# Two causal attentions in a fused three-layer model: scores issued behind the value product, and each tile's four query blocks taken from the widest to the narrowest

### What does this kernel compute?

```python
def diff_attention(x, w_qkv, w_o, lam_q1, lam_k1, lam_q2, lam_k2, subln_g, rel_bias, lambda_init):
    ...
    for i in range(S // Q_BLOCK):
        q0 = i * Q_BLOCK
        k_end = q0 + Q_BLOCK
        ...
        logits = jnp.einsum('bqhcd,bkhcd->bchqk', q[:, q0:k_end], k[:, :k_end]) + bias[None, None]
        logits = jnp.where(dist >= 0, logits, NEG_INF)
        p = jax.nn.softmax(logits, axis=-1)
        attn = p[:, 0] - lam * p[:, 1]
        outs.append(jnp.einsum('bhqk,bkhe->bqhe', attn, v[:, :k_end]))
    o = jnp.concatenate(outs, axis=1)
    o = rms_norm(o, subln_g, SUBLN_EPS) * (1.0 - lambda_init)
    return o.reshape(B, S, A_HEADS * 2 * A_HEAD_DIM).astype(x.dtype) @ w_o

def forgetting_attention(x, w_q, w_o, k, v, c):
    ...
        decay = c[:, :, q0:k_end, None] - c[:, :, None, :k_end]
        logits = jnp.einsum('bqhd,bkhd->bhqk', q[:, q0:k_end], k[:, :k_end]) + decay
        ...
        p = jax.nn.softmax(logits, axis=-1)
        outs.append(jnp.einsum('bhqk,bkhd->bqhd', p, v[:, :k_end]))
```

### Which lines change?

In `order2` the scores of unit u+2 (S) and their reduction and exponentials (M) move from the transposes of unit u to behind its value product (V), and W comes directly behind V. Two of the slabs go ahead of S(1) and M(1). The norm over a tile is cut into Y (ScalarE) and Z (VectorE); X moves two units earlier; the split's low half gets a token of its own, L. A tile's units are taken from 512 keys down to 128 (`qb = NB - 1 - u % NB`). The dummy matmuls remain only in units 24 and 25. Around the second attention, the whole query panel comes ahead of the forget-gate sums, and VectorE evicts the value panel ahead of the softplus steps. In the MLP loop VectorE evicts a panel ahead of the second half's taps. At the start ScalarE runs one dummy activation.

```diff
 def order2(names):
     project = "awo" if names[0] == "q2" else "bwo"
-    out = [("S", 0), ("S", 1), ("M", 0), ("D", 0)]
-    late = []
+    out, late = [("S", 0), ("M", 0), ("D", 0)], []
     for j in range(PAIRS):
         fill = [("slab", (n, j + 1), 0, h) for n in names for h in range(4)] if j < PAIRS - 1 else []
-        for n in range(9, len(fill) + 3, 2):
+        if j == 0:
+            out += fill[:2] + [("S", 1), ("M", 1)]
+            fill = fill[2:]
+        for n in range(9 - 2 * (j == 0), len(fill) + 3, 2):
             fill.insert(n, None)
         if j == PAIRS - 1:
             fill = [None] * 2 + [("slab", project, n, k) for k in range(3) for n in range(2)]
         for u in range(8 * j, 8 * j + 8):
-            if u < 31:
-                out.append(("M", u + 1))
-
-            out += [("W", u - 1)] * (u > 0 and names[0] == "q3") + [("T", u)]
-            if u < 30:
-                out.append(("S", u + 2))
-            out += [("W", u - 1)] * (u > 0 and names[0] != "q3")
+            done = u // NB - 1
+            out.append(("T", u))
             if u < 31:
                 out.append(("D", u + 1))
+            if u % NB == 0 and u and names[0] == "q2":
+                out.append(("Z", done))
+            if u > 24:
+                out.append(("L", u - 25))
             out += late
             late = []
-            done = (u - 5) // NB
-            if u % NB == 1 and u > NB and names[0] == "q2":
-                out.append(("Y", done))
             for part in ("V", "X"):
-                if part == "X" and u % NB == 2 and u > NB:
-                    out.append(("X", done))
                 if fill and (j < PAIRS - 1 or part == "X"):
                     t = fill.pop(0)
                     out += [t] * (t is not None)
                     if t is not None and t[1] != project and t[3] == len(K1024) - 1:
                         late = [("epi", t[1], t[2])]
                 if part == "V":
-                    out.append(("V", u))
+                    out += [("X", done)] * (u % NB == 0 and u > 0) + [("V", u), ("W", u)]
+                    if u % NB == NB - 1 and names[0] == "q2":
+                        out.append(("Y", u // NB))
+                    if u < 30:
+                        out += [("S", u + 2), ("M", u + 2)]
             if u in range(24, 31):
                 out.append(("O", u - 24))
-    return out + [("W", 31)] + [("Y", 7)] * (names[0] == "q2") + [("X", 7), ("O", 7)]
+    return out + [("Z", 7)] * (names[0] == "q2") + [("X", 7), ("O", 7), ("L", 7)]
...
-                    tile, qb = u // NB, u % NB
+                    tile, qb = u // NB, NB - 1 - u % NB
...
                         if fox:
                             pe.wait_ge(o2_read, 32 + 8 * (u + 1))
+                            pe.wait_ge(pT2_dve, min(NB * u + NB + 1, 32))
                         else:
                             pe.wait_ge(o2_normed, u + 1)
+                            pe.wait_ge(pT2_act, min(NB * u + NB + 1, 32))
...
-                            if u % (8 * (PAIRS - 1)) < 2:
+                            if fox and u == 0:
+                                pe.wait_ge(c_ready, 1)
+                            if u in (24, 25):
                                 keep_warm(WARM_UNIT, 2 + fox)
...
-            for k in range(3):
-                slab(("q3", 0), 0, k)
+            panel_mm(("q3", 0), 0)
...
-            slab(("q3", 0), 0, 3)
-            pe.wait_ge(c_ready, 1)
             attention(("q3", "k3", "v3"), 1)
...
+            act.wait_ge(warm_ready, 1)
+            A(std[:], rstd_bc[:, 0:NB], ACT.Copy).then_inc(table_ready, 1)
+            act.wait_ge(table_ready, 1)
...
                     taps(i, 0)
-                    taps(i, 1)
                     dve.wait_ge(fconv_tap, 88 * l + 8 * i + 4)
                     evict(i, 0, 1)
+                    taps(i, 1)
                     products(i)
...
             narrow_columns(fx, bfv[:], 2, BH)
+            qkv2(("v3", 0))
             step, q, a = softplus((fa, fe, fr, fz, fz2, fq), 18, 3)
...
-            qkv2(("v3", 0))
             qkv2(("q3", 0))
```

More of the change, by code:

```diff
@@ L431, in build @@
         x_in = [sem(f"x_in{n}") for n in range(4)]
-        warm_ready = sem("warm_ready")
+        warm_ready, table_ready = sem("warm_ready"), sem("table_ready")
         first_in, const_in = sem("first_in"), sem("const_in")
@@ L937, in scores @@
                 def scores(u):
-                    tile, qb = u // NB, u % NB
+                    tile, qb = u // NB, NB - 1 - u % NB
                     j, hh = tile // 2, tile % 2
                     width, q0 = (qb + 1) * P, qb * P
-                    if qb == 0 and hh == 0:
+                    if u % (2 * NB) == 0:
                         pe.wait_ge(evicted, 2 * (max(PAN[(names[0], j)], PAN[(names[1], j)]) + 1))
@@ L1348, in softmax_units @@
                     U = 32 * fox + u
-                    tile, qb = u // NB, u % NB
+                    tile, qb = u // NB, NB - 1 - u % NB
                     width = (qb + 1) * P
                     if kind == "M":
-                        if fox and qb == 0 and tile < 7:
+                        if fox and u % NB == 0 and tile < 7:
                             if tile:
@@ L2037, in softmax_units @@
                                                    ALU.mult, ALU.add).then_inc(r2_step, 1)
-                    elif kind == "O":
+                    elif kind == "L":
                         low(opA_lo[:, u, :], oT[:, u, :], None, opA_hi[:, u, :])
@@ L2050, in softmax_units @@
                             V.tensor_scalar(osb2[:, tile % 2, qb, :], AUX[:, 3, 0:P], st[:, 6:7], None, ALU.mult).then_inc(o2_read, 1)
-                    elif kind == "Y":
+                    elif kind == "Z":
                         dve.wait_ge(o2_std, u + 1)
```

### What does the profiler show before the change?

How to read it: one execution, slowest core, us unless ns; L and a number is a source line. 1 busy time by engine, 2 the same in 40 slices (tenths; PEclk the granted TensorE clock), 3 DMA queues, 4 the chain that set the end, 5 groups by cost and what they waited for, 6 DMA issues and landing times. The chain is left out here.

```text
span 2549.7 us, 37097 instructions
## 1 busy us (share of the span) xinstructions
PE 2484.7 (97%) x12731; PEld 2054.1 (81%) x12744; DVE 1314.8 (52%) x2044; ACT 748.1 (29%) x1396; POOL 1617.3 (63%) x1548
## 2 busy tenths in 40 slices
PE   9999999999999999999999899999989999999998
PEld 7888898888778888888787677888867777878886
DVE  8778675435226333302555468773173344787722
ACT  3564551011232111102244434331032222433300
POOL 8765666755447777776543368887653324778874
PEclk9999999999999999999999999999999999999999
DMA  5433434322224333332321123333222212333331
GB/s 163 128 101 92 114 100 133 97 71 71 67 66 124 96 98 95 96 98 83 105 65 58 50 83 93 97 95 100 78 85 71 71 59 66 84 90 98 95 99 62
DMA packets 235792, 229.22 MB, mean 90 GB/s; under 512 B 15809, under 2 KB 228289, under 8 KB 235673
## 3 DMA queue, kind: packets, MB, share of 16 engines
q1 hardware_dynamic: 212224, 204.72, 28.0%
q10 hardware_dynamic: 23448, 22.84, 3.0%
HBM read 225.29 MB, written 4.84 MB: 90 GB/s over the span
## 5 line engine op out<-in xcount | busy, mean ns | idle before, releaser
L594 POOL TENSOR_TENSOR wlo<-raw,whi 128x512 fp32r<-128x512 f32 x772 | 1056.7, 1369 | 64.5
L592 POOL TENSOR_SCALAR whi<-raw 128x512 fp32r<-128x512 f32 x772 | 562.4, 728 | 841.8 <-issue 446.9
L634 PE MATMUL PS<-opA_hi,whi 128*128 128x512 f32 x1872 | 745.0, 398 | 11.8 <-DVE fu L1935 4.3
L634 PE MATMUL PS<-opA_hi,wlo 128*128 128x512 f32 x1872 | 730.9, 390 | 0.0
L634 PE MATMUL PS<-opA_lo,whi 128*128 128x512 f32 x1872 | 730.3, 390 | 0.0
L634 PEld LDWEIGHTS PS<-opA_hi,whi 128*128 128x128 f32 x1872 | 352.6, 188 | 98.7 <-issue 14.9
L634 PEld LDWEIGHTS PS<-opA_hi,wlo 128*128 128x128 f32 x1872 | 352.1, 188 | 75.0
L634 PEld LDWEIGHTS PS<-opA_lo,whi 128*128 128x128 f32 x1872 | 352.8, 188 | 70.3 <-issue 1.2
L1945 DVE SCALAR_TENSOR_TENSOR facc<-fu,vec,facc 128x512 f32<-128x512 f32 x176 | 206.2, 1230 | 44.9 <-ACT facc L1330 44.6
L628 PE MATMUL PS<-whi,opA_hi 128*128 128x256 f32 x704 | 205.7, 292 | 0.0
L628 PE MATMUL PS<-wlo,opA_hi 128*128 128x256 f32 x704 | 198.9, 283 | 0.0
(11 more groups left out here) (306 smaller groups left out, 3310.7 us busy)
## 6 DMA issues: line engine op xcount, KB each, us to landing
raw<-in_w_in_dram SPq DMA_DIRECT2D x184, 256.0 KB, 2.8
raw<-in_ffn_w_in_dram SPq DMA_DIRECT2D x176, 256.0 KB, 2.7
raw<-in_ffn_w_out_dram SPq DMA_DIRECT2D x88, 256.0 KB, 2.8
raw<-in_a_w_qkv_dram SPq DMA_DIRECT2D x48, 256.0 KB, 2.7
raw<-in_w_ffn_gate_dram SPq DMA_DIRECT2D x44, 256.0 KB, 2.8
raw<-in_w_ffn_up_dram SPq DMA_DIRECT2D x44, 256.0 KB, 2.7
raw<-in_w_ffn_down_dram SPq DMA_DIRECT2D x44, 256.0 KB, 2.9
acs_row<-acs_dram ACTq DMA_DIRECT2D x16, 512.0 KB, 5.6
```

The costliest lines, as they stand in the source:

```text
L592: nc.gpsimd.tensor_scalar(whi[slot][:], raw[raw_slot][:], 1.0, 1.0, ALU.mult, ALU.mult).then_inc(w_high, 1)
L594: nc.gpsimd.tensor_tensor(wlo[slot][:], raw[raw_slot][:], whi[slot][:].bitcast(F32), ALU.subtract).then_inc(slab_split, 1)
L634: last = nc.tensor.matmul(psum_fm(key, panel, m), a, b[:, k, :], start=k + n == 0, stop=k == total - 1 and n == 2)
```

### How fast was the old version?

| what | value |
|---|---|
| median of 3 runs | 2551.06 us (2549.43 to 2551.54) |
| the profiled execution's own time | 2551.49 us |
| its span | 2549.7 us |
| TensorE busy | 2484.7 us, 97% |
| VectorE busy | 1314.8 us, 52% |
| ScalarE busy | 748.1 us, 29% |
| GpSimd busy | 1617.3 us, 63% |
| mean granted TensorE clock | 0.993 |
| first attention's score matmuls begin | at 1238.0 us |
| second attention's score matmuls begin | at 1899.4 us |

### What was predicted before the run?

The prediction took TensorE, busy 97% of the span, as the bound. Its terms, -7.2 - 5 - 2 - 8.8 - 5 + 8, gave -20 us, so about 2531 us, range 2518 to 2546.

### What happened to the run time?

New time over old: 1.0051, so slower.

| kernel | median, us | range | ratio to before, 95% interval |
|---|---|---|---|
| before | 2551.53 | 2549.43 to 2551.55 | |
| after | 2563.47 | 2562.75 to 2565.74 | 1.0051 [1.0038, 1.0065] |

The change makes the kernel 0.5% slower. The profiled executions have spans of 2549.7 us before and 2561.0 us after; TensorE's busy time rises from 2484.7 to 2490.3 us although the warming matmuls of four units are gone, and the mean granted clock falls from 0.993 to 0.989. So half of the loss is idle time (+5.7 us) and half is longer work (+5.6 us) at a lower clock.

The account below looks back on a forecast made before the run.

Parts of the forecast that it names:

- The third step: Last attention tiles: earlier square root and longer lead halve the value product's 6.0 us wait, 3 us, plus 2 us of clock.
- The rival in the prediction: Both attentions: ScalarE's exponentials ahead of the copy expose 0.5 us in each of 64 units, 2555 us; no separate chance given.
- The wait for the scaled output: Before each attention unit's transposes: TensorE's wait for VectorE to scale the previous output, all 7.2 us taken off.
- that of the scores for the reduction: Attention stages, mostly the two starts and last tiles: score matmuls' 6.3 us wait for the reduction, 5 us taken off.
- the forget-gate sums' 2.5 us: Forget-gate sums: their 2.5 us wait behind a whole query panel goes, of which 2 us were counted.
- The warming matmuls' line: Units 0 and 1 of both attention stages: their warming matmuls vanish, a gain of 8.8 us.
- The cost of uncovered copies: Last eight units of each attention: no slab or scores cover the copy; sixteen at about 0.5 us give 8 us back.
- The widest-first order: Attention units within a tile: taking the widest first moves widths but no work; no time was counted.

### Why was the prediction wrong?

**What was forecast and what came.** The prediction was 2531 us, 20 us faster; measured were 2563.47 us, 12 us slower (1.0051 [1.0038, 1.0065]). Most of its single terms came true. What failed was a step with no price in it: the new close of a tile, in the first attention alone.

**The main cause.** The change issues the scores of unit u+2 behind the value product of unit u, and puts that product's scaling and squares ahead of their reduction and exponentials. At each tile's end in the first attention ScalarE first swaps its table to the square root and back, 2.82 us from the squares' end to the first exponential at the first tile. Behind these exponentials stand, in order, the copy of the next transposes on ScalarE and the next factors on VectorE, and behind the factors the norm of the tile. The change also moved the tile's output transposes two units earlier, so that often only one slab covers this chain. TensorE waited 19.3 us there, and the clock behind the gaps cost about 9 us more (mean 0.93 against 0.97 over 232 us). With only the scores, their reduction and their exponentials put back ahead of the value product the kernel took 2541.65 us, 22 us less than after the change, and that wait was 3.2 us. At the first tile the chain from the end of the last product to the normed output took 3.3 us there and 7.7 us after the change. This run shows the cause; whether the scores on TensorE or the exponentials alone would do was not tried, since they were moved together.

**The links.** With the norm ahead of the factors the kernel took 2551.59 us: the wait for the norm fell to 0.6 us, but 10.9 us of waiting for the copy took its place. With the square root and so the table swap left out it took 2547.11 us. Each removes one link, and neither reaches the kernel with early scores.

**The third step failed.** It said that the earlier square root and a lead longer by one unit would halve the value product's 6.0 us of waiting in the last tiles and give clock back. There was no longer lead: scores are two units ahead in both kernels, and within a unit they now come later. In the last eight units this wait fell from 6.0 to 4.7 us only; with 3.1 us that are new at unit 7, which lost its slab, and small ones elsewhere it is 8.1 us in all. The mean clock fell from 0.993 to 0.989.

**The rival in the prediction was the better guide.** It said that ScalarE would do exponentials ahead of the copy that the product needs, in all units, for 2555 us. That late exponentials hold up what stands behind them is right, but their order is not new: in the old list too they stood ahead of the copy, and new is that they start late. The place is not all 64 units but above all the tile's close, where the swap lengthens it. It was not followed to the output transposes, which need the same engines in the same order.

**What held.** The wait for the scaled output fell from 7.2 to 0.2 us (forecast: to none), that of the scores for the reduction by 4.4 us (forecast 5), and the forget-gate sums' 2.5 us vanished (forecast 2). The warming matmuls' line fell from 21.3 to 13.0 us between 1225 and 2160 us, 8.3 us less (forecast 8.8). The stretches outside the first attention together gain 9 us; half of the warming matmuls lay inside it.

**One size came out by luck.** The cost of uncovered copies was put at 8 us, in the last eight units of each attention. The two value products' waits, with those put down to issue, rose from 2.7 to 9.9 us in the second attention and from 7.1 to 9.6 us in the first, 9.7 us together. But in the last eight units they fell from 7.0 to 5.2 us in the first attention and rose from 2.6 to 6.0 us in the second, some 1.5 us more together. The rest stands elsewhere, 6.2 us of it at unit 7 of the two attentions, which lost its slab. With the scores put back ahead of the value product, no wait of a product for a copy was longer than 0.6 us.

**One gain had no price.** TensorE's two waits in the MLP loops for `fu`, the panels that VectorE evicts there, made 4.3 us before and are gone. The new order puts that eviction ahead of the taps; it was not tried alone.

**The widest-first order was rightly given no price.** With the narrowest first again the kernel took 2562.25 us, and its wait for the norm was 19.2 us.

**Nor is the early close the cause by itself.** With the close back at its old place and the scores left late, the kernel took 2576.21 us: the waits moved to ScalarE's copies, 15.0 and 10.3 us in the first attention. An early close with early scores is the best of the kernels measured, a late close with late scores the worst.

**Beside the Trainium skill.** The Trainium skill (ScalarE: Activation LUTs, "What ACT_TABLE_LOAD costs") gives a load about 1283 ns and a switch, with a drain, about 2.66 us. The load agrees, 1.28 us; the switch does not, since two loads with a 0.20 us square root between them took 2.82 us here, and the measurement decides. The Trainium skill (ScalarE: Activation LUTs, "Table sets: the hidden batching unit") says that copies are in every set. The trace agrees: in the kernel with early scores a copy did run between the square root (at 1276.57 us) and the load back (1277.28 us), while after the change it stood behind both.

### What carries over to other kernels?

When work is moved later in a list that several engines walk in order, look not only at what it was in front of but at what it now stands behind on each engine: a table swap that ran in slack became part of TensorE's path because exponentials fell behind it. Follow the last product of a tile through every engine to the next instruction of the bottleneck, add it up, and compare it with the work that covers it; here some 7.7 us stood against one slab and a few small matmuls. An early close wants early inputs, so price the two moves together.

### What was not expected of the hardware?

After the change, five idle stretches of TensorE at the closes lasted 3.4 to 4.6 us. The windows of 8 us at two of them had a mean granted clock of 0.57 and 0.59, at the other three 0.84, 0.79 and 0.79: idle stretches of equal length (3.4 us) went with 0.57 in one place and 0.84 in another. Moving one VectorE token ahead of another (the norm ahead of the factors) took the mean over 1238 to 1470 us from 0.93 to 0.96 and the time down by 11.9 us, while the listed waits of TensorE in that stretch fell only from 30.4 to 23.8 us.
